# A mixer of attention and delta rule, once head by head, once in two phases

## The chip, the cores and the metric

The kernel runs on one core of one Trainium2 chip. The metric is the device time of one execution in microseconds (us); lower is better.

## What is computed

One step of a hybrid decoder layer in fp32: 1024 prompt tokens and 8 decode tokens (one for each of 8 sequences with 1024 past tokens in 8 pages of 128), together 1032 columns. Cut to what matters here:

```python
h = rms_norm(x, norm_mix)
fq, fk, fv, ff, gq, gk, gv, ga, gb, gz = split(h @ w_in)      # 8 attention heads of 64, 4 delta-rule heads of 128
# attention with forget gates; the decode tokens also see cache_k, cache_v through page_table
fox = softmax(fq @ k_all.T * scale + cum_logf(q) - cum_logf(k), causal) @ v_all
# delta rule in chunks, after a causal conv of width 4, SiLU and L2 norm of q and k
S_t = exp(g_t) * S_{t-1} + beta_t * k_t (v_t - exp(g_t) * S_{t-1}^T k_t)^T;  o_t = S_t^T q_t / sqrt(d_k)
o = rms_norm(o) * silu(gz)
x = x + concat(fox, o) @ w_out
x = x + (silu(conv(h2 @ W_gate)) * (h2 @ W_up)) @ w_down      # h2 = rms_norm(x)
y = rms_norm(x)
```

## The kernel before

Activations lie transposed, features on 128 partitions and the 1032 tokens in three groups of 344 columns. Every projection is three fp32r products (high by high, low by high, high by low parts) over 8 slices of 128 features: one **piece**, 24 matmuls for one tile of 128 output columns and one token group (`Tiles.project`, `split_piece`). The weights of a tile are loaded and split in a high part (ScalarE, `split`) and a low part (GpSimd, `split_lo`).

The program has stages with barriers between them: `setup` (load, transpose and norm), `gates` (forget and decay gates, with the first 9 pieces), `mixer`, and `dense` (output projection and feed-forward).

`mixer` does four steps, three in a hardware loop and a last one. Step j first does attention for the heads 2j and 2j+1: sixteen units, one head and one block of 128 queries each (`scores`, row maxima on VectorE, exponentials on ScalarE, `turn_probs`, `weigh_values`), with 12 pieces of the same step between and behind them. Then it does the delta-rule head j: conv and SiLU, L2 norms, triangular inversion in levels (`L1084`, `L1093`, `L1095`), a chain over 8 chunks (`L1105` to `L1114`), the decode state and the output norm. Nine pieces of the next step (`project_next`) stand between these.

Beside the units runs the decode attention over the past. SyncE's queue loads the pages: for each of 8 sequences `pages(b)` reads eight page numbers from on-chip memory into registers (line L869), and one DMA a page brings K, then another with the same register V (line L865). K has two buffers, V four. VectorE multiplies and reduces K (`dec_score`, L1384 and L1386); after four sequences GpSimd takes a maximum over partitions (L1280), ScalarE exponentials, GpSimd weighs the four V (L847), VectorE sums them over pages (`dec_sum_pages`, L1408), TensorE reduces over partitions (`dec_values`, L1011 and L1014).

All order is written out by hand: each engine runs its list, with semaphore waits between engines.

## Time and profile before

| | us |
|---|---|
| median of 3 runs (range) | 2171.71 (2163.35 to 2178.2) |
| profiled execution, its span | 2173.9 |
| steps 1 to 4 of the mixer | 275.3, 276.4, 274.7, 259.2 |
| from the start of `dense` to the end | 960.2 |

A profiled execution is one run taken apart by engine. Its span runs from the first to the last instruction. "PE" is TensorE, "DVE" VectorE, "ACT" ScalarE, "POOL" GpSimd and "SP" SyncE; a q behind the name means the engine's sequencer, which issues DMAs and reads registers. The granted clock (PEclk) is the share of full speed, 2.4 GHz, that TensorE was granted. The start of a matmul is exact and its end is modelled, so its rate is read from start to start.

### The profile page before, as it was taken

How to read it: one execution, taken by the hardware profiler on the slowest of the kernel's cores; microseconds unless marked ns; L12 is line 12 of the kernel's file. 1: busy time of each engine (PE TensorE's matmuls, PEld its weight loads, DVE VectorE, ACT ScalarE, POOL GpSimd, SP SyncE). 2: the span in 40 equal slices, each digit the busy share in tenths (PEclk: the TensorE clock that was granted, in tenths of full speed). 3: DMA queues.
4: the chain of work that ended last, by engine and by line, in shares of the span. 5: the costliest groups of instructions: out<-in, count | busy, mean ns of one | idle time of the engine just before them, and what ended most of it. 6: DMA issues, size and time to landing. Idle time of an engine off the chain costs nothing. (4 is left out here: it accounts for less than half of the span.)

```text
span 2173.9 us, 32293 instructions
## 1 busy us (share of the span) xinstructions
PE 1817.9 (84%) x10861; PEld 1685.8 (78%) x10861; DVE 883.7 (41%) x1566; ACT 642.6 (30%) x1030; POOL 516.3 (24%) x326
## 2 busy tenths in 40 slices
PE   4687879878698786988858695999999999799995
PEld 3675768757587675976747595999999999799995
DVE  7324551435623366234652456222222222344334
ACT  3222332222322224222322203232333332333433
POOL 4311051110521104202031123122121221344441
PEclk6887889888799878998859797999999999999997
DMA  4332210322103221032200612111111110311112
GB/s 128 89 99 78 88 40 11 110 78 88 40 4 116 79 88 40 1 112 75 78 20 2 224 49 99 39 49 48 39 50 47 44 53 20 112 44 43 41 41 88
DMA packets 205133, 140.81 MB, mean 65 GB/s; under 512 B 22673, under 2 KB 198705, under 8 KB 203968
## 3 DMA queue, kind: packets, MB, share of 16 engines
q1 hardware_dynamic: 164348, 105.61, 15.8%
q10 hardware_dynamic: 39752, 25.36, 4.1%
q0 software_dynamic: 928, 8.54, 1.0%
q8 instruction: 54, 0.88, 0.2%
q14 instruction: 51, 0.42, 0.1%
HBM read 115.35 MB, written 24.29 MB: 64 GB/s over the span
## 5 line engine op out<-in xcount | busy, mean ns | idle before, releaser
L164 PE MATMUL ps<-act_hi,w_hi 128*128 128x344 f32 x1248 | 405.5, 325 | 39.0 <-DVE act_lo L1685 21.4
L165 PE MATMUL ps<-act_lo,w_hi 128*128 128x344 f32 x1248 | 402.3, 322 | 0.0
L166 PE MATMUL ps<-act_hi,w_lo 128*128 128x344 f32 x1248 | 402.1, 322 | 0.0
L164 PEld LDWEIGHTS ps<-act_hi,w_hi 128*128 128x128 f32 x1248 | 238.3, 191 | 42.8 <-issue 27.2
L164 PE MATMUL ps<-act_hi,wm_hi 128*128 128x344 f32 x672 | 238.7, 355 | 9.6 <-POOL wm_lo L649 9.6
L166 PEld LDWEIGHTS ps<-act_hi,w_lo 128*128 128x128 f32 x1248 | 238.2, 191 | 0.0
L165 PEld LDWEIGHTS ps<-act_lo,w_hi 128*128 128x128 f32 x1248 | 237.7, 190 | 0.0
L165 PE MATMUL ps<-act_lo,wm_hi 128*128 128x344 f32 x672 | 229.2, 341 | 0.0
L166 PE MATMUL ps<-act_hi,wm_lo 128*128 128x344 f32 x672 | 228.3, 340 | 0.0
L164 PE MATMUL ps<-act_hi,wd_hi 128*128 128x344 f32 x528 | 174.7, 331 | 22.5 <-POOL wd_lo L1903 19.8
L1759 POOL TENSOR_TENSOR w_lo<-w_raw,w_hi 128x1024 fp32r<-128x1024 f32 x42 | 100.6, 2395 | 376.3 <-ACT w_hi L1792 376.3
L166 PE MATMUL ps<-act_hi,wd_lo 128*128 128x344 f32 x528 | 169.5, 321 | 0.0
L165 PE MATMUL ps<-act_lo,wd_hi 128*128 128x344 f32 x528 | 169.4, 321 | 0.0
L1903 POOL TENSOR_TENSOR wd_lo<-wd_raw,wd_hi 128x256 fp32r<-128x256 f32 x88 | 122.1, 1388 | 157.4 <-ACT wd_hi L1918 157.4
L164 PEld LDWEIGHTS ps<-act_hi,wm_hi 128*128 128x128 f32 x672 | 140.0, 208 | 24.5 <-issue 21.0
L649 POOL TENSOR_TENSOR wm_lo<-wm_raw,wm_hi 128x1024 fp32r<-128x1024 f32 x28 | 77.8, 2783 | 301.3 <-ACT wm_hi L645 301.3
L1956 DVE TENSOR_TENSOR act_lo<-ffn_act,act_hi 128x1032 fp32r<-128x1032 f32 x64 | 78.9, 1233 | 153.8 <-ACT act_hi L1915 153.8
L165 PEld LDWEIGHTS ps<-act_lo,wm_hi 128*128 128x128 f32 x672 | 139.7, 208 | 0.3
L166 PEld LDWEIGHTS ps<-act_hi,wm_lo 128*128 128x128 f32 x672 | 138.8, 207 | 0.0
L164 PEld LDWEIGHTS ps<-act_hi,wd_hi 128*128 128x128 f32 x528 | 99.7, 189 | 35.2 <-POOL wd_lo L1903 21.0
L1167 ACT ACTIVATE region<-region,mix_small 128x128 f32<-128x128 f32 (+3 forms) x64 | 49.6, 775 | 256.6 <-DVE mix_small L1353 237.2
L977 PE MATMUL ps<-kT,qT 64*128 64x512 f32 (+2 forms) x192 | 88.6, 573 | 24.2 <-DVE mix_small L1353 23.8
(325 smaller groups left out, 2985.0 us busy)
## 6 DMA issues: line engine op xcount, KB each, us to landing
w_raw<-in_w_up SPq DMA_DIRECT2D x44, 512.0 KB, 3.7
region<-in_cache_k SPq DMA_DIRECT2D x256, 64.0 KB, 1.9
region<-in_cache_v SPq DMA_DIRECT2D x256, 64.0 KB, 1.9
wm_raw<-in_w_in ACTq DMA_DIRECT2D x28, 512.0 KB, 4.2
wd_raw<-in_w_down SPq DMA_DIRECT2D x88, 128.0 KB, 2.3
x_scratch<-xT POOLq DMA_DIRECT2D x1, 4128.0 KB, 11.4
ffn_act<-mix_scratch SPq DMA_DIRECT2D x8, 516.0 KB, 9.1
ffn_act<-x_scratch SPq DMA_DIRECT2D x1, 4128.0 KB, 20.5
```

Of the source, the lines that this page charges most:

```text
L164: pe.matmul(out, w_hi, a_hi, start=first, stop=False)
L165: pe.matmul(out, w_hi, a_lo, start=False, stop=False)
L166: return pe.matmul(out, w_lo, a_hi, start=False, stop=last)
L649: pool.tensor_tensor(self.w_lo[:, i % 2], self.w_raw[:, i % 2], self.w_hi[:, i % 2].bitcast(F32), ALU.subtract).then_inc(self.w_split_lo.s ...
L977: mm = pe.matmul(ps[:, 3 + a // 512, 0:b - a], qT[rows, i * P:(i + 1) * P], kT[rows, a:b], start=True, stop=True)
L1167: act.activation(p, p, ACT.Exp, bias=neg_max[:, u:u + 1], scale=-1.0, accum_out=row_sum[:, u:u + 1]).then_inc(expd.sem, 1)
L1759: pool.tensor_tensor(w_lo[:, i], w_raw[:, i], w_hi[:, i].bitcast(F32), ALU.subtract).then_inc(w_split_lo, 1)
L1903: pool.tensor_tensor(w_lo[:, i], w_raw[:, i], w_hi[:, i].bitcast(F32), ALU.subtract).then_inc(w_split_lo, 1)
L1956: dve.tensor_tensor(v.lo[:, slot], act_t[:, ds(k, 1)].rearrange("p a n -> p (a n)"), v.hi[:, slot].bitcast(F32), ALU.subtract).then_inc(a_ ...
```

## The change

`mixer` becomes two functions with a barrier between them. `fox` does the attention of all four head pairs, and with it all remaining 75 pieces, conv, SiLU and L2 norms of the delta rule, whose q, k, v and z go to a buffer in DRAM. `gdn` then does the delta rule, two heads at a time, in two pairs; their instructions alternate on TensorE.

In `fox` a step has a prologue and eight **slots**, one for each query block, in which both heads of the pair are done. 21 pieces stand at the places of `PIECE_PLACE`. Nothing is in a hardware loop.

The pages are loaded by `load_pages_of`: for every page of K and again for every page of V a register is read, and its DMA issued. V has two buffers, so it is done in four pairs q of sequences (`weigh`, `sum_pages`, `past_values`); pairs 2 and 3 of step j are done in the slots of step j+1. The places of the loads in SyncE's list, and of the pairs in the lists of GpSimd, VectorE and TensorE, are given by slot.

```diff
+PIECE_PLACE = ((-1, "a"), (-1, "b"), (0, "a"), (0, "b"), (1, "a"), (1, "b"), (2, "a"), (2, "b"), (3, "a"), (3, "b"),
+               (4, "a"), (4, "b"), (5, "a"), (5, "b"), (5, "c"), (6, "a"), (6, "b"), (6, "c"), (7, "a"), (7, "b"), (7, "c"))
+EARLY_PIECES = 9
+
...
+        v_past = sb("v_past", [P, 2, PAGES, P])
+        k_past = sb("k_past", [P, 2, PAGES, P])
...
+            def load_pages_of(j, dst, cache, b, loaded):
+                settle(sp, "sp")
+                for g in range(PAGES):
+                    page = sp.value_load(v.page_ids[0:1, b * PAGES + g:b * PAGES + g + 1], min_val=0, max_val=NP_ - 1)
+                    sp.dma_start(dst[:, b % 2, g], cache[0, ds(page, 1)].rearrange("a p h d -> p (a h d)")[:, j * P:(j + 1) * P]).then_inc(loaded[b % 2].sem, 16)
+
+            def load_k(j, b):
+                need(sp, k_used, j, b - 1)
+                load_pages_of(j, k_past, t["cache_k"], b, k_loaded)
+
+            def load_v(j, q):
+
+                need(sp, dval_done, j, q)
+                for b in (2 * q, 2 * q + 1):
+                    load_pages_of(j, v_past, t["cache_v"], b, v_loaded)
+
...
+            load_ck(0)
+            load_k(0, 0)
+            load_k(0, 1)
+            for j in range(STEPS + 1):
+                for slot in range(-1, NBLK):
+                    if j < STEPS:
+                        if slot in (0, 2, 4, 5):
+                            for b in {0: (2, 3), 2: (4,), 4: (5, 6), 5: (7,)}[slot]:
+                                load_k(j, b)
+                        if slot == 4:
+                            load_v(j, 0)
+                        if slot == 6:
+                            load_v(j, 1)
+                        if slot == 7 and j + 1 < STEPS:
+                            load_ck(j + 1)
+                            load_k(j + 1, 0)
+                            load_k(j + 1, 1)
+                    if j > 0:
+                        if slot == 0:
+                            load_v(j - 1, 2)
+                        if slot == 1:
+                            store_mix(j - 1)
+                        if slot == 2:
+                            load_v(j - 1, 3)
+                        if slot == 4:
...
+            def past_values(j, q):
+
+                need(pe, v_summed, j, q + 1)
+                need(pe, dval_out, j, q)
+                if q == 2:
+                    need(pe, normed, j, 1)
+                if q == 0:
+                    need(pe, kv_out, j, 1)
+                pe.matmul(ps[:, 7, 0:32], v.ones[:], score[:, 2 * q:2 * q + 2].rearrange("p b g h -> p (b g h)"), start=True, stop=True)
+                for b in range(2):
+                    mm = pe.matmul(ps[:, 7, 32 + b:33 + b], v_past[:, b, 0], v.ones[:, 0:1], start=True, stop=True)
+                mm.then_inc(dval_done.sem, 1)
+
+            def turn_kv(j):
+
...
+            def slot(j, i):
+                if i < NBLK - 1:
+                    scores(j, i + 1, 0)
+                if i:
+                    weigh_values(j, i - 1)
+                project(j, i, "a")
+                if 4 <= i + 1 < NBLK:
+                    scores(j, i + 1, 1)
+                turn_probs(j, i, 0)
+                project(j, i, "b")
+                turn_probs(j, i, 1)
+                project(j, i, "c")
+                if i in L2_SLOT:
+                    l2_sums(j, L2_SLOT.index(i))
+                if i == TAIL_SLOT:
+                    turn_tail(j)
+
+            for j in range(STEPS + 1):
+                prologue(j)
+                for i in range(NBLK):
+                    if j and i in (2, 4):
+                        past_values(j - 1, i // 2 + 1)
+                    if j < STEPS:
+                        slot(j, i)
+                        if i == 6:
+                            past_values(j, 0)
+
+
...
+            def weigh(j, q):
+                need(pool, dexp, j, q // 2 + 1)
+                for b in (2 * q, 2 * q + 1):
+                    need(pool, v_loaded[b % 2], j, 128 * (b // 2 + 1))
+                    vb = v_past[:, b % 2].rearrange("p g (h d) -> p (g h) d", h=2)
+                    probs = score[:, b].rearrange("p g h -> p (g h)")
+                    ins = pool.tensor_tensor(vb, vb, probs.unsqueeze(2).broadcast_to([P, 2 * PAGES, FD]), ALU.mult)
+                ins.then_inc(v_weighed.sem, 1)
...
+            SPLIT_AT = {0: 5, 1: 6, 3: 7, 4: 8, 5: 9, 6: 10, 7: 11}
+            for j in range(STEPS + 1):
+                if j < STEPS:
+                    make_diag(j, 0)
+                    make_diag(j, 1)
+                for i in range(NBLK):
+                    if j < STEPS and i + 2 < NBLK:
+                        make_diag(j, i + 2)
+                    if j and i in (0, 2):
+                        weigh(j - 1, 2 + i // 2)
+                    if j < STEPS:
+                        if i == 3:
+                            all_max(j, 0)
+                        if i == 4:
+                            weigh(j, 0)
+                        if i == 6:
+                            all_max(j, 1)
+                            weigh(j, 1)
+                        if i in SPLIT_AT and SPLIT_AT[i] + 7 * j < NTILES:
+                            tiles.split_lo(pool, SPLIT_AT[i] + 7 * j)
...
+            def sum_pages(j, q):
+
+                need(dve, v_weighed, j, q + 1)
+                for n in (4, 2, 1):
+                    ins = dve.tensor_tensor(v_past[:, :, 0:n], v_past[:, :, 0:n], v_past[:, :, n:2 * n], ALU.add)
+                    if n > 1:
+                        dve.drain()
+                ins.then_inc(v_summed.sem, 1)
+
...
+                        if i == 0:
+                            normalise(j - 1)
+                        if i == 1:
+                            sum_pages(j - 1, 2)
+                        if i == 3:
+                            sum_pages(j - 1, 3)
+                        if i == 4:
+                            dec_result(j - 1)
...
+                        context(j, 1)
+                        taps(j, 0)
+                    if i == 2:
+                        taps(j, 1)
+                        dec_score(j, 2)
+                    if i == 3:
+                        context(j, 2)
+                        dec_score(j, 3)
+                        dec_max(j, 0)
+                    if i == 4:
+                        dec_less_max(j, 0)
+                        taps(j, 2)
+                        dec_score(j, 4)
+                    if i == 5:
+                        l2_scale(j, 0)
+                        sum_pages(j, 0)
+                        dec_score(j, 5)
+                    if i == 6:
+                        dec_score(j, 6)
+                        dec_score(j, 7)
+                        dec_max(j, 1)
+                    if i == 7:
+                        past_out(j, 0)
+                        dec_less_max(j, 1)
+                        l2_scale(j, 1)
...
-
-            with eng.Fori(0, STEPS - 1) as j:
-                step(j, False)
-            step(STEPS - 1, True)
...
-        PIECE_AT = (0, 1, 3, 5, 7, 9, 11, 13)
-        DEC_SCORE_AT = (1, 2, 4, 6, 10, 12, 14)
-        DEC_PV_AT = 9
...
-            def load_past(j, dst, cache, b, loaded, pages):
-                for g, page in enumerate(pages):
-                    sp.dma_start(dst[:, b, g], cache[0, ds(page, 1)].rearrange("a p h d -> p (a h d)")[:, ds(j * P, P)]).then_inc(loaded.sem, 16)
-
-            def pages(b):
-                settle(sp, "sp")
-                return [sp.value_load(v.page_ids[0:1, b * PAGES + g:b * PAGES + g + 1], min_val=0, max_val=NP_ - 1)
-                        for g in range(PAGES)]
-
-            def load_k(j, b, ids):
-                load_past(j, k_past, t["cache_k"], b % 2, k_loaded[b % 2], ids)
-
-            def load_v(j, b, ids):
-                load_past(j, v_past, t["cache_v"], b % 4, v_loaded, ids)
-
...
+            def invert_levels(pair):
+                for l in range(1, 7):
+                    for s, h in heads(pair):
+                        for hf in range(2):
+                            n = 2 * (l - 1) + hf
+                            need(pe, level_ready[s], pair, l + 1)
+                            if l > 1:
+                                need(pe, xy_out[s], pair, n - 1)
+                            for c in range(4 * hf, 4 * hf + 4):
+                                mm = pe.matmul(ps[:, 4 * s + hf, (c % 4) * P:(c % 4 + 1) * P], level(h, l)[:, c], inv[s][:, c], start=True, stop=True)
+                            mm.then_inc(z_done[s].sem, 1)
+                    for s, h in heads(pair):
+                        for hf in range(2):
+                            n = 2 * (l - 1) + hf
+                            need(pe, z_out[s], pair, n + 1)
+                            for c in range(4 * hf, 4 * hf + 4):
+                                at = (c % 4) * P // 2
+                                if l < 6:
+                                    pe.matmul(ps[:, 4 * s + 2 + hf, at:at + P // 2], invT[h][:, c], halves(z_mat[s][:, c], l)[:, :, 0], start=True, stop=True)
+                                mm = pe.matmul(ps[:, 4 * s + 2 + hf, 256 + at:256 + at + P // 2], z_mat[s][:, c], halves(invT[h][:, c], l)[:, :, 1], start=True, stop=True)
+                            mm.then_inc(xy_done[s].sem, 1)
...
-                def dec_values(half):
-
-                    wait(pe, dexp, j, half + 1)
-                    if half:
-                        wait(pe, dec_out, j, half)
-                    else:
-                        wait(pe, dself_out, j)
-                    r = slice(4 * half, 4 * half + 4)
-                    pe.matmul(ps[:, 2, 0:64], v.ones[:], score[:, r].rearrange("p b g h -> p (b g h)"), start=True, stop=True)
-                    wait(pe, v_summed, j, half + 1)
-                    for b in range(4):
-                        mm = pe.matmul(ps[:, 2, 64 + b:65 + b], v_past[:, b, 0], v.ones[:, 0:1], start=True, stop=True)
...
-                def dec_sum_pages(half):
-
-                    wait(dve, v_weighed, j, half + 1)
-                    for n in (4, 2, 1):
-                        ins = dve.tensor_tensor(v_past[:, :, 0:n], v_past[:, :, 0:n], v_past[:, :, n:2 * n], ALU.add)
-                        if n > 1:
-                            dve.drain()
-                    ins.then_inc(v_summed.sem, 1)
```

SyncE's list at the page loads of one sequence. Before, inside a step of the loop (L869 reads a page number, L865 issues):

```order
L869 TENSOR_LOAD page_ids [waits m_kpast_used]
L869 ISA x2
L869 TENSOR_LOAD page_ids
...
L869 ISA x2
L865 ISA
L865 DMA region<-in_cache_k 128x128
...
L865 DMA region<-in_cache_v 128x128 x8
L869 TENSOR_LOAD page_ids [waits m_kpast_used]
```

Of the change, slot 2 of the third step, K of sequence 4 and then the V pair 3 of the step before (L882 reads, L883 issues):

```order
L882 TENSOR_LOAD page_ids [waits m_kpast_used]
L882 ISA x2
L883 ISA
L883 DMA k_past<-in_cache_k 128x128
L882 TENSOR_LOAD page_ids
...
L882 TENSOR_LOAD page_ids [waits m_dval_done]
L882 ISA x2
L883 ISA
L883 DMA v_past<-in_cache_v 128x128
```

The eight reads stood in front of sixteen DMAs; now each of the sixteen DMAs has a read of its own, and V waits behind K in the list.

GpSimd's list in the decode attention. Before (L1280 is the maximum over partitions, L847 weighs V, L649 is the low split of a weight tile):

```order
L1280 ISA [waits m_dmax_ready]
L1280 ISA mix_small<-mix_small 128x8
L694 ISA [waits m_dexp]
L847 ISA
L847 TENSOR_TENSOR region<-region,mix_small 128x1024 [waits m_vpast_loaded]
L847 TENSOR_TENSOR region<-region,mix_small 128x1024 x3
L694 REGISTER_ALU
L649 TENSOR_TENSOR wm_lo<-wm_raw,wm_hi 128x1024 [waits m_w_split_hi]
```

Of the change, from the start of a step (L1289 prepares the diagonal of a slot's scores, L1298 weighs V, L730 is the low split):

```order
L1289 TENSOR_TENSOR ck_diag<-ck_row,causal 128x256 [waits m_scored,m_ck_loaded]
L1289 TENSOR_TENSOR ck_diag<-ck_row,causal 128x256 [waits m_scored] x2
L1298 TENSOR_TENSOR v_past<-v_past,fox_small 128x1024 [waits m_vpast_loaded0,m_dexp]
L1298 TENSOR_TENSOR v_past<-v_past,fox_small 128x1024 [waits m_vpast_loaded1]
L730 TENSOR_TENSOR wm_lo<-wm_raw,wm_hi 128x1024 [waits m_w_split_hi]
L1289 TENSOR_TENSOR ck_diag<-ck_row,causal 128x256 [waits m_scored]
...
L1305 ISA [waits m_dmax_ready]
```

The weighing moved into pairs, each between the preparations of slots, with a weight tile's low split behind it.

TensorE's list at the past values. Before, inside a step (L1011 and L1014 are `dec_values`, L999 the weighing of values, L977 the scores of a unit):

```order
L999 MATMUL ps<-region 128x64 [waits m_pv_out,m_p_out_a]
L999 MATMUL ps<-region 128x64
L694 ISA
L1011 MATMUL ps<-mix_small,ones 128x64 [waits m_dself_out,m_dexp]
L1014 MATMUL ps<-ones,region 128x1 [waits m_v_summed]
L1014 MATMUL ps<-ones,region 128x1 x3
L694 REGISTER_ALU
L977 MATMUL ps<-kT,qT 128x512 [waits m_scored]
```

Of the change, where slot 2 of a step begins (L986 turns probabilities of slot 1, L971 is the scores of slot 3, L1000 the weighing of values, L178 the first matmul of a piece):

```order
L986 MATMUL ps<-ident,prob 128x128
L1011 MATMUL ps<-fox_small,ones 128x32 [waits m_normed,m_dval_out,m_v_summed]
L1013 MATMUL ps<-ones,v_past 128x1 x2
L971 MATMUL ps<-kT,qT 128x512 [waits m_scored]
L971 MATMUL ps<-kT,qT 128x512
L1000 MATMUL ps<-probT,v_nat 64x128 [waits m_pv_out,m_p_out_b,m_p_out_a]
L1000 MATMUL ps<-probT,v_nat 64x128 x3
L178 MATMUL ps<-h_hi,wm_hi 128x344 [waits m_piece_out,m_w_split_lo]
```

Two waits for a sum of past values a step became four, each in front of the matmuls of the slot that follows.

## Rows read from the trace of the kernel before

**Rows 1.** The page: the span.

```profile
span 2173.9 us, 32293 instructions
```

**Rows 2.** By stretch: length, busy time and instructions by engine, granted clock, DMA share, GB/s.

```profile
128.15:403.45 275.30, 224.69 (x1304) 198.24 (x1304) 121.03 (x252) 75.89 (x145) 52.43 (x25) 0.85 0.23 67
...
954.47:1213.70 259.23, 192.03 (x1087) 163.93 (x1087) 122.26 (x254) 68.50 (x132) 43.26 (x21) 0.80 0.19 57
```

**Rows 3.** By stretch, the same columns: the attention part of the second step.

```profile
403.45:545.00 141.55, 113.80 (x611) 98.25 (x611) 67.97 (x167) 36.07 (x77) 15.27 (x9) 0.83 0.33 94
```

**Rows 4.** Timeline of SyncE's queue in step two: start, length, operation, count.

```profile
450.78 4.28 SPq L865 DMA_DIRECT2D region<-in_cache_k  x8
...
465.23 13.39 SPq L865 DMA_DIRECT2D region<-in_cache_k  x16
493.54 7.46 SPq L865 DMA_DIRECT2D region<-in_cache_v  x16
```

**Rows 5.** Line L869, reads of page numbers: count, duration in ns (least/median/most).

```profile
L869 SPq TENSOR_LOAD <-page_ids x256: 261/267/1117, 129.2 to 1064.0; - x128
L869 SPq FUSED_REGOPS  x256: 147/147/186, 129.7 to 1064.3; - x128
```

**Rows 6.** Line L865, page DMAs: the same columns; time from issue to landing.

```profile
L865 SPq FUSED_REGOPS  x256: 37/86/124, 133.8 to 1068.6; - x128
...
L865 SPq DMA_DIRECT2D region<-in_cache_k x256: 332/333/1246, 134.4 to 1068.7; - x128
...
DMA to landing us min/median/max: 1.8/1.9/4.3
```

**Rows 7.** Timeline of SyncE's queue in setup: a register read and a DMA, looped.

```profile
5.56 40.36 SPq L173 DMA_DIRECT2D dec_bias<-in_cache_logf  x28
```

**Rows 8.** Groups by line: count, busy us, mean ns of one, idle before and releaser.

```profile
L649 POOL TENSOR_TENSOR wm_lo<-wm_raw,wm_hi 128x1024 fp32r<-128x1024 f32 x28 | 77.8, 2783 | 301.3 <-ACT wm_hi L645 301.3
...
L847 POOL TENSOR_TENSOR region<-region,mix_small 128x1024 f32<-128x1024 f32 x32 | 61.0, 1930 | 68.4 <-issue 68.4
...
L1408 DVE TENSOR_TENSOR region<-region 128x2048 f32<-128x2048 f32 (+2 forms) x24 | 54.7, 2278 | 54.6 <-POOL region L847 53.4
...
L1384 DVE TENSOR_TENSOR region<-region,z_silu 128x1024 f32<-128x1024 f32 x32 | 39.0, 1217 | 22.6 <-DMA region<-in_cache_k 22.6
```

**Rows 9.** Timeline of GpSimd in step two.

```profile
467.47 0.39 POOL L1280 PARTITION_ALL_REDUCE mix_small<-mix_small  x1 [38.54 <-issue]
477.45 7.47 POOL L847 TENSOR_TENSOR region<-region,mix_small 128x1024 f32<-128x1024 f32 x4 [9.58 <-issue]
```

**Rows 10.** Timeline of TensorE in step two, after a wait for past values.

```profile
491.49 1.87 PE L1014 MATMUL ps<-ones,region 128*128 128x1 f32 x8 [12.01 <-DVE region L1408]
...
498.18 0.49 PE L166 MATMUL ps<-act_hi,wm_lo 128*128 128x344 f32 x1
498.46 0.49 PE L164 MATMUL ps<-act_hi,wm_hi 128*128 128x344 f32 x1
...
500.36 0.32 PE L165 MATMUL ps<-act_lo,wm_hi 128*128 128x344 f32 x1
500.52 0.32 PE L166 MATMUL ps<-act_hi,wm_lo 128*128 128x344 f32 x1
```

**Rows 11.** By stretch, the last head alone: begin, levels, chain, tail.

```profile
1098.50:1148.26 49.76, 30.61 (x166) 29.13 (x164) 26.07 (x40) 10.38 (x18) 13.87 (x6) 0.62 0.07 22
1148.26:1173.20 24.94, 22.82 (x194) 21.91 (x194) 7.54 (x19) 4.78 (x8) 4.71 (x2) 1.00 0.00 1
1173.20:1188.50 15.30, 14.27 (x80) 11.41 (x80) 2.70 (x9) 4.20 (x16) 0.00 (x0) 0.89 0.00 0
1188.50:1209.04 20.54, 9.94 (x30) 5.18 (x30) 7.62 (x16) 6.08 (x8) 0.00 (x0) 0.67 0.10 30
```

**Rows 12.** Timeline of TensorE, two starts of a level.

```profile
1148.26 2.23 PE L1084 MATMUL ps<-region 128*128 128x128 f32 x16
...
1153.84 2.23 PE L1084 MATMUL ps<-region 128*128 128x128 f32 x16
```

More of the change, by code:

```diff
@@ L234, in _ @@
             pool.memset(v.head_ones[FD:P, 1], 1.0)
+            pool.memset(v.head_rows[:], 1.0)
             pool.drain()
+            for half in range(2):
+                rows = v.head_rows[:, half * FD:(half + 1) * FD]
+                pool.affine_select(out=rows, in_=rows, compare_op=ALU.is_ge, fill=0.0, base=(NBLK - 1, -NBLK)[half],
+                                   pattern=[[0, FD]], channel_multiplier=(-1, 1)[half])
+            pool.tensor_tensor(v.row_of[:], v.ident[0:2 * NBLK, 0:NBLK], v.ident[0:2 * NBLK, NBLK:2 * NBLK], ALU.add)
             for l in range(7):
@@ L537, in _ @@
             mm.then_inc(turned, 1)
[L538 to L539 removed]
+            for q in range(3, EARLY_PIECES):
+                tiles.project(pe, q // NG, q % NG)
         @block.vector
@@ L699, in mixer, with rounds_of, copy_out_at, fox @@
+def rounds_of(i):
+    return 1 if i < 4 else 2
+ROUND_AT = {}
+for _i in range(NBLK):
+    for _p in range(rounds_of(_i)):
+        ROUND_AT[_i, _p] = len(ROUND_AT)
+NROUND = len(ROUND_AT)
+def copy_out_at(i, h):
+    return i if i < 4 else 4 + 2 * (i - 4) + h
+COPIES = 12
+def fox(nc, t, v, tiles):
     with ExitStack() as scope:
@@ L718, in blocks, with gdn, sb @@
+PAIR = 2
+PAIRS = GH // PAIR
+def gdn(nc, t, v):
+    with ExitStack() as scope:
+        def sb(name, shape, dt=F32):
+            return v.sb(name, shape, dt, scope)
+        ps = v.ps
         def blocks(ap):
@@ new lines, in gdn, with part @@
+        v_new = [sb(f"g_vnew{s}", [P, GD]) for s in range(PAIR)]
+        small = [sb(f"g_small{s}", [P, 128]) for s in range(PAIR)]
+        def part(n, width=SEQ):
+            return [work[s][:, n, 0:width] for s in range(PAIR)]
+        k_beta, v_beta, k_dec, aT, qkT, decayT, eg_row, k_scaled = (part(n) for n in range(8))
+        oT, o_sq, o_rstd = part(8, TOK), part(5, TOK), part(7, TOK)
+        inv, z_mat = [blocks(a) for a in k_scaled], [blocks(a) for a in eg_row]
+        invT = [blocks(beta_row[h][:]) for h in range(GH)]
@@ L855, in mixer, with heads @@
+        passed = v.mixer_sem("g_passed_pool")
+        def heads(pair):
+            return [(s, PAIR * pair + s) for s in range(PAIR)]
         block = scope.enter_context(nc.Block())
```

1823 lines of the change are left out of this document (1006 added, 817 removed).

## The prediction

> **What bounds the kernel now.** I read the page for the span first [rows 1], then the stretches between the barriers. The mixer runs from 128.15 to 1213.70 us, 1085.6 us [rows 2], and `dense` takes the 960.2 us to the end of the span. `dense` is not touched, so the question is what becomes of 1085.6. In a full step TensorE is busy for 225 of 275 us, by modelled ends, at a granted clock of 0.85 [rows 2]; no engine is full. The attention part is 141.6 us of the second step [rows 3], so some 134 us of a step are delta rule and pieces of the next step. The last step's delta-rule part, without pieces, takes 110.5 us in its four stretches [rows 11]; three of these have a clock below 1, as TensorE waits for other engines there. That is the room which two heads at a time could fill.
>
> The second thing to see is SyncE's queue, since every page passes through it in order. Eight K DMAs are issued in 4.28 us; in the row with sixteen the read of eight page numbers lies between the two halves, and it takes 13.39, so the reads cost 13.39 - 2 x 4.28 = 4.8 us [rows 4]. Sixteen V DMAs without reads take 7.46 us [rows 4]. A step of before issues 64 reads and 128 DMAs: 8 x 4.8 + 8 x 4.28 + 8 x 3.73 = 102 us, beside a step of 275. It is seen once: TensorE stands 12.01 us for the sum over past values [rows 10].
>
> **What the change does, part by part.**
>
> Page loads. Each of the 128 pages of a step now has a read of its own in front of its DMA. Eight pages, one sequence of K or of V, cost 4.8 + 4.28 = 9.1 us; I use 9.0, since the read and the DMA overlap in nothing that the row of sixteen shows. A step has 16 such groups, 144 us of SyncE instead of 102. Bounds: the medians of the instructions alone are 0.267 + 0.147 for the read and 0.086 + 0.333 for the issue [rows 5, 6], 0.83 us a page, 6.7 a group; the same pair of instructions in the loop of setup takes 40.36 / 28 = 1.44 us a page [rows 7], 11.5 a group. The value taken is nearest to straight-line code of the same line, which it is.
>
> The waits in that queue. K has two buffers: K of sequence b waits until VectorE has done `dec_score` of b-2. V has two buffers instead of four: a pair waits until TensorE has reduced the pair before. VectorE's and TensorE's lists are fixed by slot, so a late pair holds up all that stands behind it: `past_values` stands in front of the matmuls of slots 2 and 4, and the low split of a weight tile behind `weigh` on GpSimd. I follow one middle step from the end of `dec_score` 0, t = 0:
> - SyncE issues K2, K3 and the V pair 2 of the step before: 9 + 9 + 18 = 36, landed at 38 (1.9 us, [rows 6]). One weighing remains, 1.9, and a sum of 2.4 [rows 8]: `sum_pages` has three instructions of 1024, 512 and 256 elements, VectorE takes 1.22 for 1024 in `dec_score`, and the three of before took 54.7 / 8 = 6.8 us for four sequences. That is 42.4. TensorE then does `past_values`, the slot and its pieces, VectorE the scores and conv taps in front of `dec_score` 2, 19 us: 61.5.
> - K4 and V pair 3, 27 us, landed at 90.5, weighed and summed at 95. TensorE slot 4 and VectorE up to `dec_score` 4, 24.5 us: 119.5. (K5 lies beside this.)
> - K6 and V pair 0, 27 us, landed at 148, weighed, then the low split of 2.4 (2.8 is the mean, [rows 8]) that a piece of slot 6 needs: 152.5. Slot 6 and `past_values`, 19.5: 172.
> - V pair 1, 18 us, landed at 192, summed at 196.4. Prologue of the next step and slot 0, 30 us: 226.5.
>
> So 108 us of SyncE, 7.6 of landings, 17.7 of weighing and sums and 93 of other work stand in one row: 226.5 us a step. The numbers for the other work are estimates by matmul counts: a piece is 24 matmuls 0.16 us apart, 3.8 us, when the clock is full [rows 10], and 21 pieces are 79 us; the attention of two heads with its turns, L2 sums and wide columns comes to some 55 to 60. Of this about 140 us, 93 are on the path and the rest beside the loads. GpSimd's maximum over partitions, with 9.6 us until it can weigh [rows 9], lies beside loads; without that cover it would add up to 10 us twice a step.
>
> The clock. After the wait of 12 us TensorE's matmuls were 0.28 us apart, the level of 1.2 GHz, and later 0.16, that of 2.4 [rows 10]: from 491.49 to some time behind 498.5 at half, 3 to 4 us lost. Four waits of 15 to 30 us a step give 10 us: 237 a step. In step 0 there is no step before: 156.5 + 3. The last step has the end of its V pairs behind it: 246 + 8. `fox` starts its first `dec_score` 26 us after 128, at 154, and ends at 154 + 159.5 + 2 x 237 + 254 = 1041.5.
>
> The delta rule in pairs. One level of one head takes 5.58 us [rows 12], and TensorE is busy for nearly all of it (22.8 of 24.9 us), at full clock [rows 11]. Two heads therefore do not share a level: five levels of 10.7 and a last of 7.1, with 7 for a slow start, are 68 us. The begin is 33 us alone (49.76 less a slow first and second level of 17, [rows 11]); I take 45 for two. The chain of 15.3 has 14.3 of matmuls, but by modelled ends; 19 for two. Tail 20.5, 21 for two; 4 for the matmuls between: 157 a pair, two pairs and the first load 321. Before, four heads took 442 with next pieces in the gaps. Bounds of a pair: 130, if begin and tail cost as for one and the clock is full; 2 x 110.5 = 221, if nothing overlaps.
>
> **The sum.** Barrier 3, `gdn` 321, barrier 2.5: `dense` starts at 1368 instead of 1213.7, which is 154 later. 2173.9 + 154 = 2328; the profiled run lies 2.2 over the median of 2171.71, so 2326 for a median. I predict **2325 us**.
>
> A place where the Trainium skill speaks against this: the page DMA: Bandwidth & Descriptors, section Issuing engines are not separate DMA queues, says that the time a sequencer takes to initiate a DMA is usually small relative to the DMA itself. Here it is not: nine us of issue against 1.9 of landing [rows 4, 6]. By that rule the loads would leave the path, which is the first rival. The same page, section Latency and other measured facts, gives a floor of about 600 ns for a register read; the row has 267. By the page's figure, an estimate: 0.33 us more for a page, 2.7 a group, and with 45 groups on the path 120 us more, 2445.
>
> **The rivals.**
>
> *Not slower: the loads are hidden.* If reads and issues overlapped, or the DMA paid less than I take, `fox` would be bound by TensorE: four steps of about 145 to 150 us, `fox` ending near 765, total about 2050. About 45 groups of eight pages stand on the path (5 in step 0, 12 in each other step, 4 at the end). To take back 154 us a group must be 3.4 us cheaper: 5.6 instead of 9.0, 0.70 us a page. The instructions alone last 0.83 [rows 5, 6], so a lower price for each does not get there (6.7 a group gives 2325 - 45 x 2.3 = 2220); only overlap of a page's read with the DMA before it does, period about 0.57, total near 2120. Against it: in the row of sixteen the reads add fully [rows 4]. For it: no row shows read and DMA in turn in straight-line code. 0.09, time 2050 to 2150.
>
> *Worse: the clock or the price.* If TensorE does not return to full clock between the waits, the 93 us of other work a step grow by up to 65, mostly matmuls, and 3.3 such steps give 2325 + 210 = 2535. With the loop's price of 11.5 a group it is 2325 + 45 x 2.5 = 2440. For it: 0.80 to 0.85 as granted clock with fewer waits [rows 2, 3]. Against: within 8 us of work the clock came back [rows 10]. 0.13 together, 2420 to 2540.
>
> *The pair of heads.* No overlap gives 2 x 221 + 7 = 449, so 2453; the lower bound 267, so 2271. It moves the sum and does not turn its sign; 0.1 for beyond 2400, and the good side is inside my range. That two heads do not alternate at all on TensorE can't be: their order is written out.
>
> *The change hits near zero* by partial gains of loads (6.7) and pair (130): 2325 - 104 - 54 = 2167. 0.07.
>
> **How the numbers follow.** Forecast, slower by the row of page loads, 2200 to 2420: 0.66 with 2325 as its middle; hidden loads 0.09; partial gains 0.07; worse clock or price 0.13, the pair beyond 2400 0.05 of its own. The range 2190 to 2430 leaves out the hidden loads, most of partial gains and the far end of the worse cases. A measurement can tell about 1% of no change, 22 us: faster by more 0.11, within 0.05, slower by more 0.84.
>
> **What would show it.** Right: in the trace after, SyncE's queue shows groups of eight at about 1.1 us a page with no gap before the V pairs; TensorE idles 60 to 90 us a step in four pieces, released by the sum over pages and by the scores of VectorE that wait for K; `fox` ends near 1040 us; a pair of delta-rule heads takes near 157; `dense` keeps its 960. Wrong: a step of 150 us with TensorE at full clock; page pairs nearer than 0.7 us; V pairs landing before TensorE reaches slots 2 and 4; or a pair of heads near 220.

## The result, and the profile after

The changed kernel takes 2355.25 us (2352.78 to 2364.55) beside 2171.18 of the kernel before: ratio 1.0849, 95% interval 1.0814 to 1.0885. That is slower by 8.5%, 1.3% above the forecast of 2325.

The page after: span, busy time of TensorE, granted clock in 40 slices, and the groups by line that wait longest in the attention phase (last columns: mean ns of one, idle before and its releaser).

```profile
span 2363.0 us, 32633 instructions
PE 1715.1 (73%) x10865; PEld 1603.1 (68%) x10865; DVE 899.3 (38%) x1514; ACT 683.1 (29%) x1090; POOL 545.3 (23%) x363
...
PEclk6899887788668767666897979899999999999998
...
L1011 PE MATMUL ps<-fox_small,ones 128*128 128x32 f32 x32 | 9.0, 373 | 296.5 <-DVE v_past L1404 296.5
...
L1404 DVE TENSOR_TENSOR v_past<-v_past 128x1024 f32<-128x1024 f32 (+2 forms) x48 | 79.8, 1662 | 322.5 <-POOL v_past L1298 320.0
...
L1298 POOL TENSOR_TENSOR v_past<-v_past,fox_small 128x1024 f32<-128x1024 f32 x32 | 60.8, 1900 | 541.9 <-DMA v_past<-in_cache_v 534.3
```

TensorE is busy for 1715 us, fewer than the 1818 before, and the span of the profiled execution is 189 longer; that execution lies 9 us above the median, so distances between its profile and another can differ by as much from those between medians. One short matmul, the reduction of past values (L1011), has 296.5 us of idle time in front of it, and its releaser is the sum over pages (L1404), which waits for GpSimd's weighing (L1298), which waits for the V DMA. The three rows are one chain, read backwards.

By stretch, from one first score of a step to the next, then the last step, the delta-rule phase and `dense` (columns as in [rows 2]):

```profile
153.40:322.80 169.40, 129.67 (x840) 114.38 (x838) 79.02 (x156) 64.13 (x119) 31.91 (x19) 0.90 0.29 86
322.80:575.00 252.20, 137.99 (x850) 119.60 (x850) 92.28 (x174) 64.35 (x117) 42.30 (x25) 0.76 0.23 68
575.00:827.50 252.50, 142.54 (x850) 123.46 (x850) 92.16 (x173) 64.33 (x117) 42.28 (x25) 0.75 0.23 68
827.50:1093.45 265.95, 87.08 (x498) 67.70 (x498) 82.05 (x168) 48.98 (x84) 33.21 (x21) 0.65 0.16 50
1093.45:1404.93 311.48, 242.33 (x1816) 227.77 (x1816) 147.69 (x268) 87.87 (x176) 77.55 (x32) 0.84 0.18 63
1404.93:2363.00 958.07, 877.95 (x5434) 859.42 (x5434) 340.60 (x476) 307.11 (x415) 267.33 (x154) 0.96 0.19 63
```

TensorE has about 140 us of work in a middle step of 252, at a clock of 0.75, where [rows 2] had 0.85. Of the rest, 80.7 us lie in three waits for the sum over pages and 16.7 in one wait for a weight tile's low split. `dense` keeps its time.

SyncE's queue in the second step (start, length, operation, count; this answers to [rows 4]):

```profile
284.11 59.59 SPq L883 DMA_DIRECT2D k_past<-in_cache_k  x32
344.58 17.21 SPq L883 DMA_DIRECT2D v_past<-in_cache_v  x16
...
394.30 8.48 SPq L883 DMA_DIRECT2D k_past<-in_cache_k  x8
403.63 16.89 SPq L883 DMA_DIRECT2D v_past<-in_cache_v  x16
430.64 33.48 SPq L883 DMA_DIRECT2D k_past<-in_cache_k  x16
464.98 18.28 SPq L883 DMA_DIRECT2D v_past<-in_cache_v  x16
...
497.14 8.10 SPq L883 DMA_DIRECT2D k_past<-in_cache_k  x8
515.04 18.22 SPq L883 DMA_DIRECT2D v_past<-in_cache_v  x16
```

Eight pages with their reads take 8.1 to 9.1 us, as in the 17.21 for sixteen. The K rows that last longer hold waits: the row at 284.11 has K0 and K1 of this step, and then K2 and K3, which start only when the first score has ended, at 325.2. The V pair follows at 344.58. VectorE in the same step (L1380 is the first half of a score, L1404 the sum over pages of a V pair):

```profile
322.77 1.22 DVE L1380 TENSOR_TENSOR k_past<-k_past,q_wide 128x1024 f32<-128x1024 f32 x1
...
365.28 6.95 DVE L1404 TENSOR_TENSOR v_past<-v_past 128x1024 f32<-128x1024 f32 x3 [33.30 <-POOL v_past L1298]
...
390.97 1.22 DVE L1380 TENSOR_TENSOR k_past<-k_past,q_wide 128x1024 f32<-128x1024 f32 x1
...
424.13 3.01 DVE L1404 TENSOR_TENSOR v_past<-v_past 128x1024 f32<-128x1024 f32 x3 [23.36 <-POOL v_past L1298]
...
452.71 1.22 DVE L1380 TENSOR_TENSOR k_past<-k_past,q_wide 128x1024 f32<-128x1024 f32 x1
...
486.88 7.01 DVE L1404 TENSOR_TENSOR v_past<-v_past 128x1024 f32<-128x1024 f32 x3 [19.37 <-POOL v_past L1298]
...
536.82 6.95 DVE L1404 TENSOR_TENSOR v_past<-v_past 128x1024 f32<-128x1024 f32 x3 [7.67 <-POOL v_past L1298]
...
574.96 1.22 DVE L1380 TENSOR_TENSOR k_past<-k_past,q_wide 128x1024 f32<-128x1024 f32 x1
```

These are the stations of the prediction's walk through a step. From t = 325.2: sum of pair 2 begins at 40.1 (40.0 by the prediction's 42.4 less the sum), score 2 ends at 68.2 (61.5), sum of pair 3 ends at 101.9 (95), score 4 at 129.9 (119.5), the last V pair is issued by 208 (190), the next first score ends at 252.2 (226.5, and 237 with the clock). Three of the four sums take 7.0 us instead of 2.4, the other 3.0; where GpSimd does nothing beside, as in the last step, one takes 2.49. GpSimd's rows say what stands beside:

```profile
363.35 1.90 POOL L1298 TENSOR_TENSOR v_past<-v_past,fox_small 128x1024 f32<-128x1024 f32 x1 [6.92 <-DMA v_past<-in_cache_v]
365.21 2.34 POOL L730 TENSOR_TENSOR wm_lo<-wm_raw,wm_hi 128x1024 fp32r<-128x1024 f32 x1
367.50 1.70 POOL L1289 TENSOR_TENSOR ck_diag<-ck_row,causal 128x256 f32<-128x256 f32 x1
369.17 2.78 POOL L730 TENSOR_TENSOR wm_lo<-wm_raw,wm_hi 128x1024 fp32r<-128x1024 f32 x1
...
422.19 1.90 POOL L1298 TENSOR_TENSOR v_past<-v_past,fox_small 128x1024 f32<-128x1024 f32 x1 [6.91 <-DMA v_past<-in_cache_v]
424.05 0.72 POOL L1289 TENSOR_TENSOR ck_diag<-ck_row,causal 128x256 f32<-128x256 f32 x1
```

Behind pair 2 GpSimd splits two tiles and prepares a diagonal, all beside the sum; behind pair 3 it has 0.72 us of work.

The delta rule: two starts of a level, both heads together.

```profile
1146.32 3.79 PE L1693 MATMUL ps<-g_work 128*128 128x128 f32 x32
...
1157.03 3.23 PE L1693 MATMUL ps<-g_work,g_gc 128*128 128x128 f32 x27
```

10.71 us for two heads is a little under twice the 5.58 of one [rows 12].

### The profile page after: what moved, and what is told of

It is laid out like the page before. It is cut to its first block and busy times, and to the rows that moved or that the text cites. A ratio compares the mean times of both kernels' runs of the same rounds, so it can differ in the third digit from the quotient of the medians.

```text
span 2363.0 us, 32633 instructions
## 1 busy us (share of the span) xinstructions
PE 1715.1 (73%) x10865; PEld 1603.1 (68%) x10865; DVE 899.3 (38%) x1514; ACT 683.1 (29%) x1090; POOL 545.3 (23%) x363
## 5 line engine op out<-in xcount | busy, mean ns | idle before, releaser
L178 PE MATMUL ps<-act_hi,w_hi 128*128 128x344 f32 x1248 | 404.5, 324 | 45.8 <-DVE act_lo L2109 27.9
L178 PEld LDWEIGHTS ps<-act_hi,w_hi 128*128 128x128 f32 x1248 | 237.0, 190 | 49.3 <-issue 33.9
L178 PE MATMUL ps<-h_hi,wm_hi 128*128 128x344 f32 x672 | 232.2, 346 | 49.3 <-POOL wm_lo L730 49.3
L1011 PE MATMUL ps<-fox_small,ones 128*128 128x32 f32 x32 | 9.0, 373 | 296.5 <-DVE v_past L1404 296.5
L179 PE MATMUL ps<-h_lo,wm_hi 128*128 128x344 f32 x672 | 223.7, 333 | 0.0
L180 PE MATMUL ps<-h_hi,wm_lo 128*128 128x344 f32 x672 | 222.9, 332 | 0.0
L1011 PEld LDWEIGHTS ps<-fox_small,ones 128*128 128x128 f32 x32 | 7.8, 290 | 301.7 <-DVE v_past L1404 300.6
L1404 DVE TENSOR_TENSOR v_past<-v_past 128x1024 f32<-128x1024 f32 (+2 forms) x48 | 79.8, 1662 | 322.5 <-POOL v_past L1298 320.0
L178 PE MATMUL ps<-act_hi,wd_hi 128*128 128x344 f32 x528 | 174.3, 330 | 23.0 <-POOL wd_lo L2327 20.8
L1298 POOL TENSOR_TENSOR v_past<-v_past,fox_small 128x1024 f32<-128x1024 f32 x32 | 60.8, 1900 | 541.9 <-DMA v_past<-in_cache_v 534.3
L178 PEld LDWEIGHTS ps<-h_hi,wm_hi 128*128 128x128 f32 x672 | 134.9, 201 | 56.5 <-POOL wm_lo L730 50.3
L179 PEld LDWEIGHTS ps<-h_lo,wm_hi 128*128 128x128 f32 x672 | 134.4, 200 | 0.0
L180 PEld LDWEIGHTS ps<-h_hi,wm_lo 128*128 128x128 f32 x672 | 133.9, 199 | 0.0
```

The source lines that it names most:

```text
L178: pe.matmul(out, w_hi, a_hi, start=first, stop=False)
L179: pe.matmul(out, w_hi, a_lo, start=False, stop=False)
L180: return pe.matmul(out, w_lo, a_hi, start=False, stop=last)
L1011: pe.matmul(ps[:, 7, 0:32], v.ones[:], score[:, 2 * q:2 * q + 2].rearrange("p b g h -> p (b g h)"), start=True, stop=True)
L1298: ins = pool.tensor_tensor(vb, vb, probs.unsqueeze(2).broadcast_to([P, 2 * PAGES, FD]), ALU.mult)
L1404: ins = dve.tensor_tensor(v_past[:, :, 0:n], v_past[:, :, 0:n], v_past[:, :, n:2 * n], ALU.add)
```

## The experiments

Steps below are from one first score to the next. Times are medians; the kernel before took 2171 to 2177 beside them, and each ratio is to that. Waits, clocks and lengths of steps are from the profiled execution of each run. A mark `...` in a cut of code stands for lines left out.

**One DMA for a sequence.** 2090.3 us, ratio 0.960 (0.957 to 0.964).

```diff
-                for g in range(PAGES):
-                    page = sp.value_load(...)
-                    sp.dma_start(dst[:, b % 2, g], cache[0, ds(page, 1)] ...
+                sp.dma_start(dst[:, b % 2], cache[0, b * PAGES:(b + 1) * PAGES] ...
```

> The changed kernel with one DMA for each sequence of K and of V, from eight consecutive pages, in place of eight register reads and eight page DMAs (the page table is left out, so the decode attention sees other pages). SyncE's cost for a group falls from 9.0 us to about 0.5. Theory A (page issue stands on the path, by the lockstep of loads and slots): a step of the attention phase goes from 252 us to what TensorE needs with its remaining waits, 150 to 170 us; total 2030 to 2100. Theory B (the phase is long for other reasons: half clock, conv and norms beside the scores, lists in slots): a step stays above 225, total above 2250.

The time is as theory A has it; a step takes 178 to 181 us, not 150 to 170, and TensorE still waits 106.5 us in all for the sums of V pairs. Theory B is out.

**No register reads.** 2151.7 us, 0.988 (0.985 to 0.992), a step of 194.

```diff
-                    page = sp.value_load(...)
+                    page = b * PAGES + g
```

> The changed kernel with fixed page numbers: eight page DMAs for each sequence stay, the register reads go (the page table is left out). A group costs 4.3 us instead of 9.0. Theory A: about 45 groups on the path give 45 x 4.7 = 210 us back at most, less where other work is late next: 2150 to 2200. Theory B: less than 60 us, above 2295.

In the trace of this run a group takes 3.7 to 4.1 us instead of 8.6, some 4.7 less, and the time is 203.5 us shorter: the prediction's 45 groups on the path would give 210. Its point of no change, 5.6 us a group, lies between the two prices, and this run lies beyond it, as it should; by a straight line between the two runs no change would be near 4.4, an estimate. The 45 does not hold further down: with one DMA for a sequence hardly any issue is left, and the gain is 265, not 45 x 8.6 = 387.

**V ahead of K.** 2117.0 us, 0.972 (0.968 to 0.975), with all work left in.

```diff
+                    if j > 0:
+                        if slot == 0:
+                            load_v(j - 1, 2)
+                        if slot == 2:
+                            load_v(j - 1, 3)
                     if j < STEPS:
...
+                        if slot == 4:
+                            load_k(j, 5)
+                            load_v(j, 0)
+                            load_k(j, 6)
...
-                    if j > 0:
-                        if slot == 0:
-                            load_v(j - 1, 2)
```

> The changed kernel with the V pair ahead of the K loads of the same slot in SyncE's list (slot 0: V pair 2, K2, K3; slot 2: V pair 3, K4; slot 4: K5, V pair 0, K6). Price of each page as it is. Theory A: TensorE waits 18, 9 and 9 us less a step for past values, as the V pair no longer stands behind K loads that wait for the scores of the same slot: 36 us in three steps, total 2230 to 2270. Rival A' (only the sum of issue counts, SyncE is full and order is nothing): within 15 us of 2355. Theory B: within 25 us of 2355.

Twice what was expected: 238 us, 78 a step. SyncE in the third step:

```profile
463.03 19.02 SPq L883 DMA_DIRECT2D v_past<-in_cache_v  x16
488.91 17.05 SPq L883 DMA_DIRECT2D k_past<-in_cache_k  x16
```

And VectorE's first score there:

```profile
485.59 1.21 DVE L1387 TENSOR_TENSOR k_past<-k_past,q_wide 128x1024 f32<-128x1024 f32 x1
```

The V pair starts at 463.03, 25 us ahead of the end of the first score (488.0). In the change it starts 19 us behind that end, in the second step and in the third. The expectation had counted only the issue of K2 and K3. In front of K2 stands a wait for the first score, and it held up a V pair whose own buffers were free: in the second step of the change TensorE had reduced the pair before by 294.7, and the next pair starts at 344.58. The queue is in order, and its head was blocked. SyncE's own waits in the change say how long it stood at such a head (L1382 ends a score and so frees a K buffer; us in all, times, longest):

```profile
SPq L863 <- DVE fox_small L1382: 309.5, 20, 31.3
```

With V ahead it is 54.6 us in 12 waits. So SyncE was not full in the change. It stood in a ring: its next K load waited for a score, the scores and TensorE's matmuls stood behind the sum over a V pair, and that V pair stood in SyncE's list behind the K load.

**Only slot 0.** 2251.7 us, 1.038 (1.035 to 1.041), steps of 215 and 211.

```diff
+                    if j > 0 and slot == 0:
+                        load_v(j - 1, 2)
                     if j < STEPS:
...
                     if j > 0:
-                        if slot == 0:
-                            load_v(j - 1, 2)
```

> The changed kernel with only V pair 2 (of the step before) ahead of K2 and K3 in slot 0; slots 2 and 4 as in the change. Theory A1, formed after the runs before: V did not only wait for the issue of K2 and K3 (18 us) but for the wait in front of K2, the end of the first score of the same slot, some 25 us after its own buffer is free. Then the pair starts about 43 us earlier in three steps: 105 to 130 us less, 2225 to 2250. Theory A2 (only the issue time of the K loads counts): 18 us in three steps, 2295 to 2310.

104 us, 37 to 42 a step, just short of A1's 105 to 130 and twice A2's 54: the blocked head counts (A1), not the issue time alone (A2). Slots 2 and 4 have the other 135.

**One DMA and V ahead.** 2049.9 us, 0.944 (0.941 to 0.948). 

```diff
+                sp.dma_start(dst[:, b % 2], cache[0, b * PAGES:(b + 1) * PAGES] ...
...
+                    if j > 0:
+                        if slot == 0:
+                            load_v(j - 1, 2)
```

> V pairs ahead of K loads and one DMA for each sequence from eight consecutive pages (the page table is left out): the attention phase without head-of-line waits and without page issue. Theory A: what is left is TensorE with half clock after short waits, VectorE and the order of slots: step 150 to 162 us, total 2030 to 2060. If a step stays at 175, the page issue no longer counts once the order is right: 2105 to 2120.

By stretch, one step (columns as before):

```profile
459.90:620.50 160.60, 133.36 (x850) 115.25 (x850) 82.92 (x175) 64.39 (x117) 42.36 (x25) 0.91 0.36 106
```

A step takes 160.6 us at a clock of 0.91. This is as expected. Order without price gives 175, price without order 178, both 161, neither 252: each alone takes away most of the same wait.

**Splits ahead of the weighing.** 2338.6 us, 1.078 (1.075 to 1.081), a step of 242.

```diff
-                    if j and i in (0, 2):
-                        weigh(j - 1, 2 + i // 2)
...
                         if i in SPLIT_AT and SPLIT_AT[i] + 7 * j < NTILES:
                             tiles.split_lo(pool, SPLIT_AT[i] + 7 * j)
+                    if j and i in (1, 2):
+                        weigh(j - 1, 1 + i)
```

> The changed kernel with GpSimd's low splits ahead of the weighing of the V pair in its list (splits 5 and 6 ahead of pair 2, splits 8 and 9 ahead of pair 0, splits 10 and 11 ahead of pair 1), so that VectorE's sum over pages (7.0 us while GpSimd splits, 3.0 without) runs alone and TensorE's piece doesn't wait for a split behind a late load. Theory C (contention and splits cost): three sums 4 us shorter, one wait of 12 us for a split gone, about 20 us a step: 2270 to 2290. Rival (the loads set the time, GpSimd's order is nothing): 2340 to 2360.

Neither: 17 us. The sum at pair 2 has only 0.73 us of GpSimd's work beside it now, and at pair 0 none; VectorE's rows:

```profile
360.26 3.00 DVE L1406 TENSOR_TENSOR v_past<-v_past 128x1024 f32<-128x1024 f32 x3 [32.47 <-POOL v_past L1298]
...
479.40 2.49 DVE L1406 TENSOR_TENSOR v_past<-v_past 128x1024 f32<-128x1024 f32 x3 [19.37 <-POOL v_past L1298]
```

3.00 and 2.49 instead of 6.95 and 7.01: the sums are slow where GpSimd's splits run beside them. A step of the profile is 10 us shorter, half of what was expected: TensorE's wait of 16.7 for the split goes, its waits for sums fall from 80.7 to 70.5, and those for scores grow from 5.5 to 19.1. What the shorter sums alone are worth is not shown, as the same edit moved the splits.

**All three: V ahead, splits ahead, kept page numbers.** 2138.9 us, 0.985 (0.982 to 0.988), slower than V ahead alone. The cut shows the kept numbers; the other two edits are as above.

```diff
+            KEPT = (2, 3)
+            ids = {b * PAGES + g: page_of(b * PAGES + g) for b in KEPT for g in range(PAGES)}
...
-                    page = sp.value_load(...)
+                    page = ids[b * PAGES + g] if b in KEPT else page_of(b * PAGES + g)
```

> V pairs ahead of K loads, splits ahead of weighing, and the page numbers of sequences 2 and 3 kept in sixteen registers over all steps, so that V pair 1 and K2, K3 cost 4.3 us a group. Theory A with C: against 2117 with V ahead alone, 8 us a step from pair 1 (its wait in front of the prologue is the longest there), 7 to 12 a step from splits and sums: 2035 to 2075. If TensorE at its granted clock is the bound already: 2100 to 2117.

Both bounds missed. SyncE's V pair 2 and GpSimd behind it:

```profile
470.64 17.56 SPq L889 DMA_DIRECT2D v_past<-in_cache_v  x16
```

```profile
509.46 2.34 POOL L730 TENSOR_TENSOR wm_lo<-wm_raw,wm_hi 128x1024 fp32r<-128x1024 f32 x1 [11.11 <-ACT wm_hi L726]
511.76 3.76 POOL L1311 TENSOR_TENSOR v_past<-v_past,fox_small 128x1024 f32<-128x1024 f32 x2
```

The pair is issued by 488.2 and weighed at 511.76: the split that now stands ahead waited 11.11 us for ScalarE's part. What helps while loads are late hurts once they are early.

**V ahead and kept numbers**, GpSimd's order as in the change: 2087.2 us, 0.961 (0.957 to 0.964), a step of 165. The cut is against the run before this one.

```diff
-                    if j and i in (1, 2):
-                        weigh(j - 1, 1 + i)
+                    if j and i in (0, 2):
+                        weigh(j - 1, 2 + i // 2)
```

> V pairs ahead of K loads and the page numbers of sequences 2 and 3 in sixteen kept registers; GpSimd's order as in the change. Theory A1 with D (D: in the run with all three, the splits ahead of the weighing waited for ScalarE and held up V pairs that had landed): pair 1 is on the path in each prologue, so 4 to 9 us a step less than 2117: 2085 to 2105. If keeping the registers was what made the run with all three slower: 2117 to 2140.

As expected. The 52 us to the run before are GpSimd's order alone, since nothing else differs; 30 us to V ahead alone are the kept numbers.

**Odd V sequences from GpSimd's queue**, with V ahead: 2098.2 us, 0.966 (0.962 to 0.969).

```diff
-                for b in (2 * q, 2 * q + 1):
-                    load_pages_of(j, v_past, t["cache_v"], b, v_loaded)
+                load_pages_of(j, v_past, t["cache_v"], 2 * q, v_loaded)
...
             def weigh(j, q):
+                need(pool, dval_done, j, q)
...
+                for g in range(PAGES):
...
+                    page = pool.value_load(...)
+                    pool.dma_start(v_past[:, 1, g], ...).then_inc(v_loaded[1].sem, 16)
```

> V pairs ahead of K loads, and the odd sequence of each V pair read and issued by GpSimd just before its weighing, so that the two sequences of a pair are issued side by side (9 us instead of 18). Theory A1: the waits for past values left (about 21 us a step, and 16, 18 and 24 us for the last three pairs) shrink by 5 to 9 us each: 2117 - 60 to 80, 2035 to 2065. If GpSimd's issue delays its splits and diagonals as much: 2105 to 2125.

A miss: 19 us instead of 60 to 80. GpSimd and SyncE at pair 3 of the second step, in slot 2 of the third:

```profile
489.80 2.43 POOL L730 TENSOR_TENSOR wm_lo<-wm_raw,wm_hi 128x1024 fp32r<-128x1024 f32 x1 [9.25 <-ACT wm_hi L726]
...
496.44 0.58 POOL L1304 DMA_DIRECT2D v_past<-in_cache_v  x1 [3.08 <-issue]
...
505.03 0.54 POOL L1304 DMA_DIRECT2D v_past<-in_cache_v  x1 [0.62 <-issue]
512.77 1.90 POOL L1310 TENSOR_TENSOR v_past<-v_past,fox_small 128x1024 f32<-128x1024 f32 x1 [7.20 <-DMA v_past<-in_cache_v]
```

```profile
483.82 17.57 SPq L883 DMA_DIRECT2D k_past<-in_cache_k  x16
502.71 8.47 SPq L883 DMA_DIRECT2D v_past<-in_cache_v  x8
```

GpSimd starts its eight issues at 496.44, behind a split that waited for ScalarE, and has issued them by 505.57. SyncE's half of the same pair stands behind K2 and K3 and is issued by 511.18; the weighing at 512.77 waits for that one. At pair 2 it is the other way: SyncE has issued its half by 460.5 and GpSimd by 473.2. Each half stands at its own place in its engine's list, and the later of the two counts; this takes back most of what the second queue gives.

**V ahead, kept numbers, and GpSimd's queue for the last two pairs only**, where nothing stands behind: 2079.1 us, 0.957 (0.954 to 0.959).

```diff
-                for b in (2 * q, 2 * q + 1):
+                for b in (2 * q, 2 * q + 1)[:1 if j == STEPS - 1 and q >= 2 else 2]:
                     load_pages_of(j, v_past, t["cache_v"], b, v_loaded)
...
+                if j == STEPS - 1 and q >= 2:
+                    need(pool, dval_done, j, q)
...
+                        pool.dma_start(v_past[:, 1, g], ...).then_inc(tail_loaded, 16)
```

> V pairs ahead of K loads, the page numbers of sequences 2 and 3 kept, and of the last two pairs of the last step, behind which nothing else is left to do, the odd sequence read and issued by GpSimd. Theory A1: the waits of 18.4 and 24.2 us at these two pairs become 14 and 17, as in the run with two queues: 2087 - 8 to 16, 2070 to 2080. If the two queues disturb each other: 2085 or more.

As expected: the waits at these two pairs, 18.4 and 24.2 us without the second queue, are 11.3 and 16.9. It is the fastest here that computes everything, 4.3% faster than the kernel before.

**One head at a time.** 2427.0 us, 1.113 (1.109 to 1.117).

```diff
-PAIR = 2
+PAIR = 1
```

> The changed kernel with the delta-rule phase one head at a time (pairs of one): what the pairing is worth. By the last head of before, 110 us for a head: the phase takes 4 x 105 to 4 x 110 + 7 instead of 311, total 2465 to 2490. Rival (pairing gains little, since TensorE is the limit in the levels): phase 330 to 370, total 2375 to 2415.

Between the two ranges, so both missed. The phase alone:

```profile
1089.05:1469.08 380.03, 281.37 (x1816) 247.41 (x1816) 141.17 (x268) 88.09 (x176) 70.06 (x32) 0.79 0.15 52
```

380 instead of 311.5: pairing gives 68.5 us, and a head in a phase of its own costs 95, not the 110.5 of [rows 11]. The two are not the same work: in the kernel before, that head's begin also held a reduction of past values and the scaling behind the L2 norms, which the change does in `fox`.

**The kernel before with a read for each page of K and V.** 2283.9 us, 1.051 (1.048 to 1.055).

```diff
-                for g, page in enumerate(pages):
+                for g, n in enumerate(pages):
+                    page = sp.value_load(...)
```

> The kernel before with the changed kernel's page loads: a register read for each page of K and again for each of V, in the places of before. SyncE has 144 us a step instead of 102 to 107. Theory A (the price counts only where a late load has something waiting behind it): the attention part of 142 us becomes as long as the queue in places, 10 to 30 us a step, total 2215 to 2290. Rival P (the price alone makes the slowdown, in any place): 42 us a step, 2330 to 2345. Rival H (hidden wherever the slots don't lock): within 15 of 2172.

113 us, 28 a step: at the top of A's range, and the rivals P and H are out. The first and the last of SyncE's fourteen rows of page loads in the second step:

```profile
429.49 9.14 SPq L866 DMA_DIRECT2D region<-in_cache_k  x8
...
586.56 8.45 SPq L866 DMA_DIRECT2D region<-in_cache_v  x8
```

The loads of a step now fill SyncE's queue for 165.5 us, from 429.49 to 595.0, with one gap of 10 us and else small ones; in the kernel before they lie within 125 us, beside an attention part of 141.6 [rows 3]. VectorE's scores wait 116.6 us in all for K, 22.6 before [rows 8]. Reads show in the old order too, two thirds of the 42 us that SyncE has more; so they are no cost of the slots alone.

## Why the prediction was right

- **The wait.** Named as predicted: SyncE's page loads, then the sum, then `past_values`, with TensorE idle in front of it. The profile shows 296.5 us there. With hardly any page issue there is no slowdown (2090 and 2050). The signs that the prediction names came for the most part: TensorE idles 80.7 us a step behind sums, in three pieces and not four, with 16.7 behind a split; only the last V pair of a step has a gap of 9.8 us in front of it in SyncE's queue.
- **The price of a group**, 9.0, measured 8.6; and its weight, 45 groups on the path, fits the run without reads (203.5 beside 210). That weight belongs to the order of the list: with the same price and V ahead the time is 238 us shorter. A read's own record lasts 268 ns, but a page costs 1.08 us with its read and 0.46 without, so a read, with the register address that hangs on it, takes some 0.6 us of the queue; the prediction's estimate of 2445 added 0.33 us a page to a price that held this already.
- **A step** of 237 is 252; against the walk without the clock's 10 us, 226.5, it is 25.7 more. A term that was too small is the sum of a pair, 2.4. That is what a sum takes with nothing beside it (2.49), but three of four take 7.0 beside GpSimd's splits, 13.8 us a step. The run with splits ahead has 10 us a step back, though not by the sums alone. Where the rest is was not tried; the clock in a step, 0.75, and the longer stretches of work between loads leave room for it, and the prediction's 10 us for the clock was not measured by itself.
- **The first and last step**, 159.5 and 254 with a barrier of 3, are 169.4 and 266 with the barrier.
- **The delta rule**, 321 and a barrier of 2.5, takes 311.5 from its first load to `dense`. Levels of 10.7 for two heads and a chain of 19 hold; the begin was priced at 45 and took 32 in the first pair and 43 in the second.
- Of the sum 154, the profile shows 191 (1404.93 against 1213.70): some 50 more in the attention phase, 12 less in the delta rule. That the two errors have opposite signs is luck, and so is a part of the nearness of the total.
- **The rivals.** Hidden loads did not come: the reads add to the DMAs in straight-line code, 1.08 us a page. The text gave its reason as price alone, with 0.70 us a page as the point of no change. That is right for the order of the change, but the order of SyncE's list was the other way out, which no rival had: with the price untouched it brings 2117. The walk itself had the V pair behind K2 and K3 and their wait for the first score, and did not ask whether it had to stand there.
- The page DMA: Bandwidth & Descriptors of the Trainium skill, section Issuing engines are not separate DMA queues, holds initiation time for usually small beside the DMA. Here a page took 1.08 us of SyncE with its read and 0.46 without, beside 1.9 us from issue to landing, and eight pages took 8.6 us of issue and 1.9 of landing behind the last; the trace does not agree.

The two phases themselves are no loss. With a read for each page on both sides, they take 2117.0 us with V ahead, and the kernel before takes 2283.9. With page issue almost out of the way they run 5.6% faster than the kernel before, but the kernel before was not run with one DMA for a sequence, nor with kept numbers, so this is not the gain of the phases alone. The change gave its gain away in SyncE's queue.

## What to carry to other kernels

In an in-order issue queue, look at what the instruction ahead of a load waits for, not only at how long it takes: a load whose buffer is free belongs ahead of one whose buffer is not. Where slots lock engines together, a late load costs every engine, so price the issue of many small dynamic DMAs by their count and follow one step by hand. An order that helps while one thing is late has to be tried again once it is not.

## What had not been expected of the hardware

- VectorE's sum over pages took 6.95 us with GpSimd's splits beside it, 3.00 with 0.73 us of GpSimd's work beside it and 2.49 with none, for the same three instructions.
- A register read and a page DMA from GpSimd, 1.23 us a page from 496.44 to 505.03, cost somewhat more than from SyncE, 1.08. In the same run another eight took 4.48 us, at 544.61 right behind GpSimd's other work; why was not tried.
